# Two fused blocks on eight cores: the second block's weights laid out step by step in device memory

### Which function is being tuned?

```python
p = jnp.einsum('btd,de->bte', h, w_in[l]) + b_in[l]
a_u, a_v, q, k, v, r, a_low, g_a, g_b = jnp.split(p, SPLIT_POINTS, axis=-1)
...
h = layer_norm(DEEPNORM_ALPHA * h + m @ w_out[l], ln1_g[l], ln1_b[l])
f = jnp.square(jax.nn.relu(h @ w_ff1[l])) @ w_ff2[l]     # w_ff1 1024 x 4096, w_ff2 4096 x 1024
h = layer_norm(DEEPNORM_ALPHA * h + f, ln2_g[l], ln2_b[l])
```

### What was edited?

The array in device memory that holds the 34 loads is filled step by step: for each step its 128 partitions, one after the other, so a step is one contiguous block as in the original matrix. The load's source is read with the matching pattern. The place in SBUF, the layout there, the order and the waits stay. A piece that is contiguous on both sides is one row of one step: 4 KB (2 KB for keys and queries).

```diff
@@ two_blocks
         for i, (name, (_, k0, k1, c0, c1)) in enumerate(own_list()):
             own_blocks.setdefault(name, []).append((i, k0 % KC))
-            streams.append(a["w_own"][i][:, 0:(k1 - k0) * (c1 - c0)].rearrange("p (k c) -> p k c", k=k1 - k0))
+            streams.append(a["w_own"][i, 0:(k1 - k0) * P * (c1 - c0)].rearrange("(k p c) -> p k c", p=P, c=c1 - c0))
@@ weight_layouts
-    own = np.zeros((len(own_list()), P, 4 * D), np.float32)
-    for n, (_, (w, *part)) in enumerate(own_list()):
-        block = tiled(i[w], *part)
-        own[n, :, :block.shape[1]] = block
+    own = np.zeros((len(own_list()), P * 4 * D), np.float32)
+    for n, (_, (w, k0, k1, c0, c1)) in enumerate(own_list()):
+        block = np.asarray(i[w])[0, P * k0:P * k1, c0:c1].reshape(-1)
+        own[n, :block.size] = block
```

### Where does the old version spend its time?

How to read it: one execution, slowest core, us unless ns; L and a number is a source line. 1 busy time by engine, 2 the same in 40 slices (tenths; PEclk the granted TensorE clock), 3 DMA queues, 4 the chain that set the end, 5 groups by cost and what they waited for, 6 DMA issues and landing times.

```text
span 526.6 us, 6788 instructions; the slowest of 8 cores (526.1 to 526.6 us)
## 1 busy us (share of the span) xinstructions
PE 514.8 (98%) x2750; PEld 382.8 (73%) x2750; DVE 305.1 (58%) x446; ACT 225.6 (43%) x304; POOL 37.4 (7%) x60
## 2 busy tenths in 40 slices
PE   8899999999999999999999999999999999999995
PEld 8778788888888888888888888973576674543331
DVE  3476969787878876677897968634336113310002
ACT  4676666667743316736256345449233002101100
POOL 0022300000000010000000101100000200000000
PEclk9999999999999999999999999999999999999999
DMA  8966889662222221321297799999989999999991
GB/s 222 298 220 202 225 243 259 116 187 79 82 80 81 81 76 39 98 87 42 86 244 199 151 261 279 315 324 312 325 276 294 327 334 353 327 343 337 346 330 33
DMA packets 13328, 112.06 MB, mean 213 GB/s; under 512 B 1932, under 2 KB 2764, under 8 KB 4208
## 3 DMA queue, kind: packets, MB, share of 16 engines
q1 hardware_dynamic: 11312, 101.34, 59.2%
q0 software_dynamic: 1616, 9.99, 9.9%
q10 hardware_dynamic: 368, 0.28, 0.2%
HBM read 111.34 MB, written 0.27 MB: 212 GB/s over the span
## 4 chain that ended last, share of the span: by engine, by line
PE 92%; DMA 4%; DVE 1%; SPq 1%; issue 1%; ACT 0%; POOL 0%; POOLq 0%; DVEq 0%
PE bank L650 19%; PE bank L652 19%; PE bank L651 19%; PE bank L1076 17%; DMA residual<-in_x 4%; PE bank L1205 3%; PE bank L1166 3%; PE bank L743 2%; PE bank L862 2%; PE bank L1234 1%; PE bank L1111 1%; PE bank L1133 1%; PE bank L1179 1%; PE bank L1192 1%; PE bank L1248 1%
## 5 line engine op out<-in xcount | busy, mean ns | idle before, releaser
L650 PE MATMUL bank<-act_t_hi,w_hi 128*128 128x512 f32 x224 | 88.1, 394 | 0.0
L652 PE MATMUL bank<-act_t_hi,w_lo 128*128 128x512 f32 x224 | 87.3, 390 | 0.0
L651 PE MATMUL bank<-act_t_lo,w_hi 128*128 128x512 f32 x224 | 87.2, 389 | 0.0
L1768 DVE TENSOR_TENSOR w_lo<-w_raw,w_hi 128x2048 fp32r<-128x2048 f32 (+2 forms) x23 | 43.9, 1918 | 23.6 <-ACT w_hi L1329 23.2
L652 PEld LDWEIGHTS bank<-act_t_hi,w_lo 128*128 128x128 f32 x224 | 42.0, 188 | 8.9
L650 PEld LDWEIGHTS bank<-act_t_hi,w_hi 128*128 128x128 f32 x224 | 42.1, 188 | 8.6 <-issue 0.2
L651 PEld LDWEIGHTS bank<-act_t_lo,w_hi 128*128 128x128 f32 x224 | 42.1, 188 | 8.4
L2438 DVE BATCH_NORM_STATS2 bn<-bank 128x6 f32<-128x512 f32 x2 | 1.4, 698 | 63.3 <-PE bank L1076 63.3
L1329 ACT ACTIVATE w_hi<-w_raw 128x2048 fp32r<-128x2048 f32 (+1 forms) x19 | 33.7, 1774 | 7.6 <-PE bank L652 6.9
L1076 PE MATMUL bank<-own_w,x_t_chunk 128*64 128x512 f32 x128 | 28.3, 595 | 0.0
L650 PE MATMUL bank<-w_hi,y_left_hi 128*128 128x512 f32 x72 | 28.2, 392 | 0.0
(11 more groups left out here) (382 smaller groups left out, 1072.8 us busy)
## 6 DMA issues: line engine op xcount, KB each, us to landing
own_w<-in_w_own SPq DMA_DIRECT2D x30, 2048.0 KB, 16.6
w_raw<-in_w_blocks SPq DMA_DIRECT2D x19, 1024.0 KB, 6.3
w_vo_sums<-in_vo_quadrants POOLq DMA_DIRECT2D x4, 1024.0 KB, 9.5
w_out_sums<-in_wo_quadrants POOLq DMA_DIRECT2D x4, 1024.0 KB, 8.9
own_w<-in_w_own SPq DMA_DIRECT2D x4, 1024.0 KB, 27.1
w_vo_sums<-in_vo_quadrants SPq DMA_DIRECT2D x3, 1024.0 KB, 6.7
residual<-in_x SPq DMA_DIRECT2D x2, 1024.0 KB, 22.3
w_out_sums<-in_wo_quadrants SPq DMA_DIRECT2D x2, 1024.0 KB, 11.7
```

The source lines that it names most:

```text
L650: pe.matmul(dst, lh, rh, start=start, stop=False, skip_group_check=onto)
L651: pe.matmul(dst, lh, rl, start=False, stop=False, skip_group_check=onto)
L652: return pe.matmul(dst, ll, rh, start=False, stop=stop, skip_group_check=onto)
L1768: return dve.tensor_tensor(dst, src, hi.bitcast(f32), ALU.subtract)
```

### How long did it take before?

| what | value |
|---|---|
| time, median of 3 | 529.72 us |
| profiled execution: its own time | 528.4 us |
| its span on the slowest core | 526.6 us (all cores 526.1 to 526.6) |
| TensorE matmul busy | 514.8 us, 98% |
| VectorE / ScalarE busy | 305.1 us, 58% / 225.6 us, 43% |
| chain that ended last | TensorE 92%, DMA 4% (the load of x at the start) |
| queue of the sync engine | 11312 packets, 101.34 MB, 59.2% of 16 engines |
| read from device memory | 111.34 MB, 212 GB/s over the span |

### Faster or slower?

Change in run time: +0.87%.

The changed kernel takes 533.66 us (median of 5, 532.65 to 537.25) against 529.72 us. The ratio is 1.0087, 95% interval 1.0065 to 1.0109, so it is slower, by under 1%: by 4.6 us at the ratio of the means, by 3.9 between the medians. Executions in which one die (four of the cores) ran at a lower granted clock are left out of every time in this document; of the kernel with 2 KB pieces by partition two are left, and so it has no ratio. The predicted time was 529.7 us, with a range up to 532.2: the direction and the range both missed.

What follows compares the result with a forecast made beforehand. The prediction took TensorE's last chain of matmuls, then the layer norm, to set the end, with saturated transfers hidden by 4.5 us of slack. The sum was 529.7 + 0 us, so 529.7 us, range 529.1 to 532.2.

Steps and rivals of the forecast that it cites:

- The transfers are saturated in this stage: Second block's weight loads: DMA engines busy all the time at 341 to 345 GB/s from 440 to 510 us, TensorE not waiting.
- 512 pieces a load: Second block's weight loads: each 2 MB load is cut into 512 pieces instead of 128, adding a piece's cost 384 times.
- Only the slack at the end counts: End of the last matmul chain: a lower rate matters only if it uses up the slack, some 4.5 us.
- The slack is 4.5 us: End of the load queue: last byte in at about 513.5 us, last load wanted at 518.1 us.
- the early stretch of 9 to 12 us: Early traffic, partly in 4 KB pieces, moves 389 GB/s in 9 to 12 us; nothing there says such pieces are slow.
- The likeliest case: Loads over 380 to 514 us: a rate 2% lower delays the last by 2.7 us, inside the slack; 529.7 us.
- The strongest way to the other side: Load queue: scattered 4 KB rows served 5% slower, 6.7 us late, end 2.2 us later, 531.9 us; chance of slower 0.25.

### Why was the prediction wrong?

**The main cause.** The change cuts the contiguous pieces of the second block's weight loads from 16 to 4 KB, and a piece has a fixed cost on its DMA engine. An undisturbed 16 KB piece takes 611 ns, four of 4 KB take 4 x 159 = 636 ns, so some 8 ns for each further piece; under load the means are 770 ns and 4 x 199 = 796 ns. The loads of the second block run as one unbroken queue from 391 us to the end of the last product, with the engines busy all the time (a share of 0.99 to 1.00 from 420 to 505 us), and the rate fell from 338 to 326 GB/s a core on average, to 321 on the slowest. At 5% that is 123 x 0.05 = 6.2 us of lag at the end of the queue, more than the slack there, and TensorE, which had waited for no weights before, waited 5.4 us on the slowest core of the slowest execution. With 4 KB pieces that lie by partition, as before the change, the kernel was still slower by a ratio of 1.0058 (1.0043 to 1.0073); with 8 KB pieces it was 1.0002; with 2 KB by partition 537.2 and 537.6 us against 529.2. By the ratios 3.1 of the 4.6 us, two thirds, are thus the pieces' own; the intervals (2.3 to 3.9 and 3.4 to 5.8 us) allow more. In the runs with 4 KB and 2 KB by partition 256 unused bytes follow each piece; what these cost, if anything, is in that figure and was not tried apart, but the mean rate also fell without them (326 GB/s with 4 KB step by step).

**Step by step: right and wrong.**

- *The transfers are saturated in this stage, and TensorE doesn't wait for them before the change.* Right: no wait for weights on any core of the kernel before, and the transfers at 338 GB/s on average from 420 to 505 us. The 341 to 345 GB/s that the prediction gives for 440 to 510 us leave out 460 to 480 us, with 334. Its 512 pieces a load are right for 28 of the 30 large loads; keys and queries have 1024 each, ahead of the stretch that counts.
- *Only the slack at the end counts.* Right, and shown: with the first 13 loads changed alone the ratio was 1.0001, with the last 21 alone 1.007. The early loads' lag was gone by the end: the transfers had a lull at 390 to 395 us, which shrank (busy share 0.76 to 0.89 on the eight cores, 0.53 to 0.78 before), and the last load landed at 515.4 us on average, as before.
- *The slack is 4.5 us.* Too large. The prediction took the busy share of 510 to 515 us, 0.64, as if all engines ended together. That gives 513.2 us; its 513.5 comes out of the bytes, 239 of 341 GB/s. But the engines run out one after the other, the last after 515 us (core 2 still has a share of 0.18 in 515 to 516 us). The last load landed at 513.7 to 516.6 us on the eight cores, and was wanted at 517.3 to 518.1: a slack of 1.2 to 3.9 us, 2.4 on average.
- *Nothing says that 4 KB pieces are slow, as the early stretch of 9 to 12 us moves 389 GB/s with them in it.* This is the step that failed. A rate over 3 us with other traffic in it is no price of a piece: a fifth of its bytes lay in 4 KB pieces, the rest in pieces of 8 KB, which cost nothing here. The price stood in the same trace, in the lengths of the early 4 KB and the late 16 KB records: 159 against 611 / 4 = 153 ns, 4% a byte. The likeliest case allowed a rate 2% lower; measured were 3.6% on average and 5% on the slowest core.
- *The strongest way to the other side: scattered rows, a rate 5% lower, the end 2.2 us later, 531.9 us.* The lag came by this way, but not from the scatter: the mean rate falls with the size of the pieces alone. The 5% was met on the slowest core and not on average. And it was priced low: its slack was too large, and it left out that the engines spread and that the clock can fall after a wait. On the slowest core the last load landed at 525.4 us, where core 0 had it at 515.9 before; 6.1 of these 9.5 us are the lag, 3.4 the spread. There the last 48 matmul records took 13.15 instead of 10.3 us, with the granted clock at 0.50 behind an idle 3.78 us.

**The second cause: the place.** Laid step by step, the mean rate is no lower than by partition (326 and 327 GB/s with 4 KB, 314 and 310 with 2 KB), but cores and engines are served unevenly: 321 to 333 GB/s instead of 326 to 328, and the last load lands 4.3 us instead of 2.7 after the moment at which equally loaded engines would be through. The slowest core sets the time. With 2 KB pieces this is plain: 543.66 us by step, 537.2 and 537.6 by partition. With 4 KB it is 1.5 us between ratios of 1.0087 and 1.0058, each against its own runs of the kernel before and with intervals that overlap (from 1.0065, up to 1.0073); two of the five executions of the changed kernel, 535.14 and 537.25 us, make the difference, the others (532.65 to 533.66) are within 1.2 us of the median by partition. So whether it costs time there is not settled. By partition the pieces also have the unused bytes behind them and by step they don't. Why scattered steps are served unevenly was not tried.

The Trainium skill, "DMA: Bandwidth & Descriptors", section "Why small descriptors are slow (HBM only)", says that each packet carries a fixed overhead of about 3 cycles inside the DMA engine, and shows it as weighty for 256 bytes. With the 850 MHz of its section "Where 436 GB/s comes from" that would be, as an estimate, 3.5 ns; the 32 bytes of descriptor that the page names besides are not in it. The trace agrees that the cost is fixed per piece, but has some 8 ns in all: (4 x 159 - 611) / 3 = 8.3 and (8 x 84 - 611) / 7 = 8.7. The measurement decides, and on a saturated queue this is felt at 4 KB already.

The Trainium skill, "HBM Reference", section "Specifications (TRN2)", says that two cores share a memory domain's bandwidth. The trace fits this with 2 KB pieces step by step: there cores 0 to 7 have 309, 317, 309, 320, 319, 309, 305 and 320 GB/s; each pair of neighbours adds up to 625 to 629, while the two of a pair differ by up to 15. What one gains its neighbour lacks. With the change itself (4 KB by step) the fit is looser: the pairs add up to 657, 655, 644 and 652, and in one pair both cores are slow (323 and 321).

### What carries over to other kernels?

Where the transfers are the busy side of a stage, price a change of layout by the trace's own lengths of one piece at both sizes, times the pieces in the queue from its last lull to its end; here 16 KB and 8 KB pieces were equal within 0.2%, 4 KB cost 3.6% of the rate and 2 KB 7 to 8%. Compare that lag with the slack of the slowest engine, not with the mean share, and add what the clock can lose in a wait (2.8 us here). A lag that formed ahead of the lull cost nothing here.

### What did the hardware show that was not expected?

- The issue itself becomes slow. The sync engine's issues of these loads (count, shortest, median and longest in ns, first and last start), in the kernel after:

```profile
L2555 SPq DMA_DIRECT2D own_w<-in_w_own x34: 367/384/14115, 66.7 to 503.9; - x34
```

  Before, the longest took 433 ns on core 0 (853 on another). One issue took 14.1 us and the last began at 503.9 instead of 490.1 us. It comes with small pieces wherever they lie: the longest took up to 0.7 us with 8 KB pieces, up to 12.6 us with 4 KB by partition and 9.6 us with 2 KB by partition. It reads as a bounded number of pieces in flight. The engines stayed at a share of 0.99 to 1.00 from 420 to 505 us, so no transfer time was lost by it there; this is read from the trace and was not tried by itself.
- The granted clock fell to 0.50 behind 3.78 us without matmuls; the fall cost 2.8 us, three quarters of the wait itself. The length of the wait alone does not decide it. In the same execution it fell to 0.50 on core 2 behind 2.70 us, and on core 4 it stayed at 1.00 behind 3.08 us (start, length, line, operation, count, idle before; core 2, then core 4):

```profile
512.45 12.22 PE L1076 MATMUL bank<-own_w,hidden_t 128*64 128x512 f32 x48 [2.70 <-DMA own_w<-in_w_own]
512.94 5.37 PE L1076 MATMUL bank<-own_w,hidden_t 128*64 128x512 f32 x24 [3.08 <-DMA own_w<-in_w_own]
```

  What decides it was not tried.
